# Mean squares of the input with tokens on partitions, and a new order of the first scaling

### What does this kernel compute?

```python
def rms_norm(x, g):
    xf = x.astype(jnp.float32)
    y = xf * lax.rsqrt(jnp.mean(xf * xf, axis=-1, keepdims=True) + RMS_EPS)
    return (y * g.astype(jnp.float32)).astype(x.dtype)

def swiglu(x, w1, w3, w2):
    return (jax.nn.silu(x @ w1) * (x @ w3)) @ w2

# the opening of the layer: x is (1, 1024, 1024), D_FF is 2816
h = x + 0.5 * swiglu(rms_norm(x, norm_ffn1), ffn1_w1, ffn1_w3, ffn1_w2)
# then: mixing (RWKV-7 heads and gated MLP), a second SwiGLU, a gated embedding, rms_norm
```

### What does the change do?

`mean_squares` takes the squares as the stationary operand, 128 tokens at a time, and a single column of 1/1024 as the moving one, so that a token's mean lands on its own partition: four columns in four banks for each half. The root and the inverse act on 128 x 4 values. The new `spread_x` multiplies each column, broadcast along its free dimension, with the identity, which puts the inverse roots on all partitions in PSUM; `scale_x` reads them there. TensorE takes `spread_x(0)` between the two halves' means and `spread_x(1)` ahead of the up products. On ScalarE `root_x(0)` moves ahead of the second unit's high parts, which are mixed with the second half's squares. On VectorE the first half's scaling goes ahead of `up_sums(1)`, and `invert_x(1)` behind the second of the second unit's three low parts.

```diff
--- before.py
+++ after.py
@@ -402,7 +402,7 @@
         up_high = [place_at(f"up_high{w}", kb, [P, 7, NB]) for w, kb in enumerate((152, 108))]
         up_low, up_full = ([place_at(f"{name}{w}", kb, [P, 7, NB], dt) for w, kb in enumerate((166, 122))]
                            for name, dt in (("up_low", F32R), ("up_full", F32)))
-        x_rs = place_at("x_rs", 32, [P, 2, NB], F32)
+        x_rs = place_at("x_rs", 32, [P, 2, NB // P], F32)
         x_sq = [place_at(f"x_sq{i}", kb, [P, 4, NB], F32) for i, kb in enumerate((40, 56, 96, 196))]
         warm = sb("warm", [P, 1])
         early_own = a_own[:].rearrange("p k c -> p (k c)")
@@ -524,7 +524,7 @@
         high_done, w_split = sem("high_done"), sem("w_split")
 
 
-        x_in = {k: sem(f"x_{k}") for k in ("scaled", "sum", "high", "low")}
+        x_in = {k: sem(f"x_{k}") for k in ("scaled", "sum", "high", "low", "rstd")}
         up_loaded = [[sem(f"up_loaded{w}{f}") for f in range(2)] for w in range(2)]
         ffn = {k: sem(f"ffn_{k}") for k in ("done", "sum", "high", "low", "copied", "read", "silued", "hid", "stored", "added")}
         unit_in = {k: sem(f"unit_{k}") for k in ("high", "low")}
@@ -1085,11 +1085,21 @@
 
             def mean_squares(h):
 
+                if h > 0:
+                    pe.wait_ge(norm["rooted"], h)
                 for k in range(KD):
                     pe.wait_ge(norm["squared"], h * X_PARTS + k // 2 + 1)
-                    done = mm(psum[:, 4 + h, :], inv_width[:].to_broadcast([P, P]), x_sq[2 * h + k // 4][:, k % 4, :],
-                              k == 0, k == KD - 1)
+                    for b in range(NB // P):
+                        done = mm(psum[:, b, 0:1], x_sq[2 * h + k // 4][:, k % 4, b * P:(b + 1) * P], inv_width[:],
+                                  k == 0, k == KD - 1)
                 done.then_inc(norm["spread"], 1)
+
+            def spread_x(h):
+
+                pe.wait_ge(norm["inverted"], h + 1)
+                for b in range(NB // P):
+                    done = mm(psum[:, 4 + h, b * P:(b + 1) * P], x_rs[:, h, b:b + 1].to_broadcast([P, P]), ident[:], b == 0, b == NB // P - 1)
+                done.then_inc(x_in["rstd"], 1)
 
             def up_product(v, p):
                 w = v % 2
@@ -1558,6 +1568,7 @@
             pe.wait_ge(made, 8)
             for h in range(HALVES):
                 mean_squares(h)
+                spread_x(h)
             for v, p in UP_ORDER:
                 up_product(v, p)
             for c, k, h in DOWN_ORDER:
@@ -1622,7 +1633,7 @@
 
             def root_x(h):
                 act.wait_ge(norm["spread"], h + 1)
-                act.activation(x_rs[:, h, :], psum[:, 4 + h, :], ACT.Sqrt, bias=rms_eps[:]).then_inc(norm["rooted"], 1)
+                act.activation(x_rs[:, h, :], psum[:, 0:NB // P, 0], ACT.Sqrt, bias=rms_eps[:]).then_inc(norm["rooted"], 1)
 
             def high_plain(p, k, h):
 
@@ -1973,14 +1984,15 @@
             high_up(0, 2)
             for q in range(1, X_PARTS):
                 square_x(0, q)
-            for piece in range(3):
-                high_up(1, piece)
-            for q in range(2):
-                square_x(1, q)
             root_x(0)
+            high_up(1, 0)
+            square_x(1, 0)
+            high_plain(1, 0, 0)
+            square_x(1, 1)
+            high_up(1, 1)
+            high_up(1, 2)
             for q in range(2, X_PARTS):
                 square_x(1, q)
-            high_plain(1, 0, 0)
             root_x(1)
             high_plain(2, HK, 0)
             copy_first(0)
@@ -2079,9 +2091,9 @@
 
             def scale_x(h, k):
 
-                dve.wait_ge(norm["inverted"], h + 1)
+                dve.wait_ge(x_in["rstd"], h + 1)
                 dve.scalar_tensor_tensor(out=xs[:, k, half(h)], in0=xs[:, k, half(h)], scalar=vec("norm_ffn1", k),
-                                         in1=x_rs[:, h, :], op0=ALU.mult, op1=ALU.mult).then_inc(x_in["scaled"], 1)
+                                         in1=psum[:, 4 + h, :], op0=ALU.mult, op1=ALU.mult).then_inc(x_in["scaled"], 1)
 
             def block(k, h):
                 return xs[:, k:k + HK, half(h)]
@@ -2503,18 +2515,19 @@
             up_sums(0)
             for piece in range(3):
                 low_up(0, piece)
-            up_sums(1)
-            for piece in range(3):
-                low_up(1, piece)
             dve.wait_ge(vecs_ready, 16)
             invert_x(0)
-            for k in range(HK + 2):
+            for k in range(HK):
                 scale_x(0, k)
+            up_sums(1)
             low_plain(1, 0, 0)
-            for k in range(HK + 2, KD):
+            low_up(1, 0)
+            for k in range(HK, KD):
                 scale_x(0, k)
+            low_up(1, 1)
             invert_x(1)
             low_plain(2, HK, 0)
+            low_up(1, 2)
             for k in range(HK, KD):
                 scale_x(1, k)
             for k in range(2):
```

### What did one profiled run look like?

One profiled execution on the slowest core, in us unless ns is written; L12 is line 12 of the kernel. 1 busy time (PEld: TensorE's weight loads), 2 busy tenths in 40 slices (PEclk: granted clock), 3 DMA queues, 4 the chain that ended last, 5 costly groups with the idle time before them and its releaser, 6 DMA issues.

```text
span 1159.6 us, 16143 instructions; the slowest of 8 cores (1148.5 to 1159.6 us)
## 1 busy us (share of the span) xinstructions
PE 1099.7 (95%) x6472; PEld 904.9 (78%) x6472; DVE 698.5 (60%) x969; ACT 419.1 (36%) x541; POOL 54.5 (5%) x64
## 2 busy tenths in 40 slices
PE   3889999999999999899999999999998899999997
PEld 1667888888888888688888888767777899888785
DVE  4997675766776765524324253525858764656887
ACT  4333223313331322222021144354563234337666
POOL 0000000000000000000000023000011200110000
PEclk9899999999999999899999999999999899989999
DMA  7012222232313223842141212110035553699980
GB/s 233 19 55 73 96 87 70 76 109 73 110 73 109 76 70 117 242 167 91 37 163 55 75 44 64 42 38 17 5 74 142 134 130 75 193 344 314 342 329 19
DMA packets 56030, 132.85 MB, mean 115 GB/s; under 512 B 29035, under 2 KB 31083, under 8 KB 50708
## 3 DMA queue, kind: packets, MB, share of 16 engines
q1 hardware_dynamic: 53296, 124.14, 33.5%
q10 hardware_dynamic: 2660, 7.67, 2.5%
HBM read 116.59 MB, written 15.20 MB: 114 GB/s over the span
## 4 chain that ended last, share of the span: by engine, by line
PE 78%; DVE 11%; ACT 4%; issue 3%; DMA 3%; SPq 1%; POOL 0%; DVEq 0%; ACTq 0%
PE psum L1071 18%; PE psum L1072 18%; PE psum L1073 18%; PE psum L1067 16%; PE psum L1062 2%; PE psum L1064 2%; PE psum L1063 2%; DVE sub_t L2295 1%; DVE sub_x L2299 1%; DMA up_full<-in_ffn_up 1%; ACT high_slot L1895 1%; DMA xl_scr<-sub_n 1%; DVE low_slot L2460 1%; DVE xs L2083 1%; DMA x_low<-xl_scr 1%
## 5 line engine op out<-in xcount | busy, mean ns | idle before, releaser
L1071 PE MATMUL psum<-b_high,up_high 128*128 128x512 f32 x616 | 242.7, 394 | 9.5 <-DVE up_low L2133 3.7
L1072 PE MATMUL psum<-b_low,up_high 128*128 128x512 f32 x616 | 242.0, 393 | 0.0
L1073 PE MATMUL psum<-b_high,up_low 128*128 128x512 f32 x616 | 241.9, 393 | 0.0
L1071 PEld LDWEIGHTS psum<-b_high,up_high 128*128 128x128 f32 x616 | 117.0, 190 | 36.3 <-issue 7.5
L1071 PE MATMUL psum<-unit_high,down_high 128*128 128x512 f32 x352 | 138.1, 392 | 5.1 <-DVE down_low L2168 5.1
L1616 ACT ACTIVATE up_high<-up_full 128x1024 fp32r<-128x1024 f32 (+1 forms) x66 | 76.8, 1194 | 179.6 <-DVE up_full L2127 137.4
L1072 PE MATMUL psum<-unit_low,down_high 128*128 128x512 f32 x352 | 137.9, 392 | 0.0
L1073 PE MATMUL psum<-unit_high,down_low 128*128 128x512 f32 x352 | 137.7, 391 | 0.0
L1073 PEld LDWEIGHTS psum<-b_high,up_low 128*128 128x128 f32 x616 | 117.0, 190 | 24.9
L1072 PEld LDWEIGHTS psum<-b_low,up_high 128*128 128x128 f32 x616 | 117.1, 190 | 24.3
L2133 DVE TENSOR_TENSOR up_low<-up_full,up_high 128x1024 fp32r<-128x1024 f32 (+1 forms) x66 | 90.4, 1398 | 3.4 <-ACT up_high L1616 1.0
(11 more groups left out here) (321 smaller groups left out, 1635.2 us busy)
## 6 DMA issues: line engine op xcount, KB each, us to landing
slot<-in_tail SPq DMA_DIRECT2D x17, 2048.0 KB, 14.5
up_full<-in_ffn_up SPq DMA_DIRECT2D x44, 512.0 KB, 3.9
unit_full<-hid_scr SPq DMA_DIRECT2D x11, 1024.0 KB, 7.8
hid_scr<-stage SPq DMA_DIRECT2D x10, 1024.0 KB, 3.9
down_full<-in_ffn_w SPq DMA_DIRECT2D x16, 512.0 KB, 5.4
raw<-in_w_in ACTq DMA_DIRECT2D x13, 512.0 KB, 5.0
raw<-in_w_in SPq DMA_DIRECT2D x9, 512.0 KB, 4.0
xs<-in_xT SPq DMA_DIRECT2D x8, 512.0 KB, 13.3
```

The lines of the kernel that those rows point to most:

```text
L1071: pe.matmul(acc, weights_high, high, start=first, stop=False)
L1072: pe.matmul(acc, weights_high, low, start=False, stop=False)
L1073: return pe.matmul(acc, weights_low, high, start=False, stop=last)
```

### How long did it take before?

| | us |
|---|---|
| median of 3 runs | 1157.26 (1156.21 to 1157.85) |
| the profiled execution's own time | 1161.42 |
| its span on the slowest core | 1159.6 |
| spans of the eight cores | 1148.5 to 1159.6 |
| TensorE busy | 1099.7 (95%) |
| VectorE busy | 698.5 (60%) |
| ScalarE busy | 419.1 (36%) |

### What happened to the run time?

About level: a run takes 0.25% more time than it did.

| | before | after |
|---|---|---|
| median, all runs of the comparison (us) | 1157.65 (20 runs) | 1159.80 (20 runs) |
| ratio after to before | | 1.0025, 95% interval 1.0013 to 1.0037 |
| spans of the eight cores in the profile (us) | 1148.5 to 1159.6 | 1152.0 to 1158.6 |
| VectorE, TensorE busy in the profile (us) | 698.5, 1099.7 | 691.7, 1103.8 |
| first up product, median of the cores (us) | 40.4 (39.2 to 41.7) | 49.5 (48.5 to 51.4) |

The kernel became slower by 0.25%, 2.9 us (0.0025 x 1157.65), with an interval of 1.5 to 4.3 us.

The account below looks back on a forecast made before the run. VectorE was taken to set the opening's pace. An earlier low part (2.6 us) plus the slow clock removed (1.7), less 0.5 lost in reads, gave 3.8 us gained: predicted 1153.5 us, range 1149.5 to 1160.0.

Parts of the forecast that it names:

- What is removed: In the opening: two reciprocals on 512 columns, 6.7 us of VectorE, and the root over 512 columns on ScalarE go.
- the price of the means: TensorE's 64 one-column products per half: 7.4 us at full clock, about twice at half; first half's means at about 24 us.
- The wait and the slow clock near 61 us: TensorE's wait for product 5's low part ends 2.6 us earlier; the slow clock of 60 to 70 us goes, 1.7 us.
- The other side: One-column products leave TensorE at lower clock, means near 15 us per half, kernel about 1163 us; chance of slower 0.23.
- beyond 110 us nothing changes: Everything in the kernel later than 110 us was taken to stay as before, with no gain or loss.

### Why was the prediction wrong?

The main cause: the mean of each half now takes 64 one-column passes of TensorE at 0.215 us, 13.8 us, at TensorE's lower clock, and the reordered work of all three engines hangs on them. The number of passes is not dear in itself: at the upper clock 64 of them at 0.107 us and the 16 wide ones of before at 0.43 us both come to 6.9 us, and at the lower clock to 13.6 us each (0.212 and 0.85 us). But under the wide ones the clock rose some 4 us in (9.0 us for the first half), and under the one-column ones it did not. The first up product starts at 49.5 us instead of 40.4 us (medians of the cores), and the row of matmuls behind it reaches the next stage (the projection behind the first SwiGLU) 4.4 us later. With 36 passes in place of 64 (two of the four token blocks of each half averaged over one block of features only), and everything else of the change, the kernel is 0.64% faster than before (ratio 0.9936, interval 0.9923 to 0.9950) where the change is 0.25% slower.

- **What bounds the opening.** The forecast said that VectorE sets the pace before the change. That reading holds: VectorE was busy 12.34 of the 13 us from 40 us on, and TensorE's waits ended with its low parts.
- **What is removed.** The two reciprocals on 512 columns, 6.7 us of VectorE, did go: each takes 0.18 us. The Trainium skill, page "VectorE: DVE Perf Modes", section "First, the fixed hardware budget", says that the reciprocal is an iterated division with a repeat count of 8. How dear it is here the trace shows: 3.35 us where a sum or difference of two operands of 512 columns takes 0.69 us. But VectorE could not use the time, since it stood 11.2 and 3.8 us waiting for the two roots.
- **The step that failed: the price of the means.** The forecast took 1.84 us for 16 such passes, from a place late in the kernel where TensorE had run wide products at full clock up to that moment, and so 7.4 us for a half's 64 and an end at about 24 us. They took 13.8 us and ended at 28.9 us. It had written "about twice that at half" clock, and its end at 24 us leaves no room for that; it gave no reason why the clock should be up. It was not: after 13.8 us of one-column passes without a gap, and as many in the second half (3.4 us, a wait of 2.5 us, 10.4 us), the first up passes still run at the lower level, 0.43 us each. With wide idle products put ahead of the means, the same passes began at 0.107 us and the granted clock fell from 1.00 to 0.50 while they ran, which doubled them to 0.212 us. The Trainium skill, page "TensorE: Matmul & The Clock Gate", section "Part 1: The HAM clock gate", says that the warm-up is a budget of time, not a number of matmuls, and that everything issued after it runs at 2.4 GHz. Under these passes that did not come true (0.215 us each for 13.8 us), and the measurement decides.
- **What that does to the first up product.** Forecast at 41.4 us, seen at 50.0 us on the slowest core. The forecast had rightly seen that it must wait for both halves' means and spread; it was the size of the means that was off. It also left out that ScalarE would be late with the second half's squares, since it now waits in the first root: TensorE stood 2.5 us for them, and 5.7 us on the slowest core of the run with 36 passes.
- **The wait and the slow clock near 61 us.** Forecast as gains of 2.6 and 1.7 us. The first turned round: on the slowest core the wait ends at 69.1 us instead of 61.7 us (medians of the cores 68.6 and 62.3 us). It is a miss of its own, too: with 36 passes, where the first half's means ended at 24.1 us as forecast, the wait still ended at 61.6 us (median of the cores), 0.8 us earlier than before and not 2.6 us. The second came true where there was something to gain: between 60 and 70 us four of the eight cores of before, the slowest among them, have a granted clock of 0.83, and none of after. The low clock between 90 and 100 us is also gone on the slowest core, and is left on three cores where before it was on six. That gives some of the delay back, and 4.4 us are left at the start of the next stage.
- **The new order and the new form together.** They cost more than the sum of what each costs. The form with the old order costs 1.1 us at that point (ratio of the times 0.9994, interval 0.9973 to 1.0016), the old form with the new order 0.5 us (one run and its profile), both together 4.4 us. With the old order VectorE makes the second weight unit's sums while TensorE adds squares; the new order puts them behind the scaling, and so behind the means. With 36 passes the new order no longer loses; whether the old order would do better or worse there is not shown.
- **The other side.** The forecast's own way to a slower kernel had the mechanism: TensorE left at its lower clock, means of near 15 us and a first up product at about 50 us. Its 1163 us were too much: measured were 1159.8 us, inside the range and on the wrong side of before.

Behind the start of the next stage the traces hold a second effect, which the forecast put at nothing ("beyond 110 us nothing changes"). From there to its end a core takes 429.3 to 440.4 us before (median 436.2), 428.3 to 436.0 us after (432.8) and 428.1 to 431.8 us with 36 passes (430.6). The cores that take 433.6 us or more are those whose granted clock is low for a while between 950 and 1030 us: five of before (down to 0.89 over 1000 to 1030 us on its slowest core), three of after, none with 36 passes. So the 4.4 us lost at the start of the next stage are in part given back, which fits a time that rose by 2.9 us (1.5 to 4.3) only, and the 2.2 us gained there with 36 passes grow to 7.4 us. These are one profile of each kernel; why the clock stays up there on more of the cores is open.

### What carries over to other kernels?

Turning a wide product into many one-column ones saves no TensorE time by itself: the trace has a weight load of 128x128 for each of the 64 passes of a half, and they took 13.8 us where 16 wide passes took 9.0 us. Price such passes from a place where TensorE came to them in the same state of its clock, and where that is in doubt put both levels into the sum, not the better one. And an order that hangs ready work behind a result is only as good as that result's time; ask what the waiting engine could have done in between.

### What did the runs show of the hardware?

- A one-column fp32 pass with 128x128 weights takes 0.107 us at the upper clock and 0.212 to 0.215 us at the lower, near the factor that the wide passes show (0.23 and 0.43 us for 512 columns of fp32r).
- The granted clock can fall while TensorE is busy without a gap: 1.00 to 0.50 in the midst of one-column passes, and the same with two 512-column fp32r passes behind every eight of them (eight passes in 0.95 us at first and in 1.70 us later).
- A 512-column fp32 product costs two passes of 0.43 us at full clock (the spacing of the weight loads in the means of the kernel before), where fp32r takes one of 0.23 us. 26 such products ahead of the means took 25.5 us, the first five passes at 0.85 us each.
- In these profiles a clock of 1.00 ahead of the first recorded change means nothing (it stands beside up passes of 0.43 us); the spacing of the passes gives the level.
